# A hybrid decoder layer: the delta rule's inverse on 64x64 blocks in two array quadrants, attention in pairs of heads

## The diff under test

The inverse is built for the two 64x64 diagonal blocks of each head alone, in levels 0 to 5. A matrix of a group is now 128 rows by 4x64 columns: the upper block stands on rows 0 to 63, the lower on rows 64 to 127. A product is two, one in the quadrant of rows and columns 0 to 63 of the array, one in the quadrant of 64 to 127. Level 6 makes only the off-diagonal 64x64 block, and the transposed inverse is then held as XU (the blocks) and OFF (that block beside the lower one), which the products with the values take in halves. Level 0 of the next chunk is moved into level 6 of the current one, so the loop has 24 steps. Copies and subtractions of Y, Z and T are 256 columns instead of 512. Attention goes by pairs of heads: the scores of two heads use the two halves of the array's rows, the weighted values of two heads the two halves of its columns, with one copy out. The key product takes beta on GpSimd ahead of time. Early gates start at gap 1 instead of 9.

```diff
-(M_ID, M_UPPER, M_HEADS, M_CAUSAL, M_SWAP, M_LEVEL) = range(6)
-N_SQ = M_LEVEL + LEVELS
+(M_ID, M_UPPER, M_HEADS, M_CAUSAL, M_SWAP, M_SMALL) = range(6)
+(B_ID, B_UPPER, B_LEVEL) = range(3)
+N_SQ = M_SMALL + 4
...
-STEPS = TB * LEVELS
+STEPS = TB * (LEVELS - 1)
+PAIRS = [(b, m) for b in range(TB) for m in range(H // 2)]
+AT_STEP = [0, 1, 2, 3, 4, 5, 6, 7, 9, 10, 12, 13, 15, 17, 19, 21]
+
+
+def pairs(n, late):
+
+    return [q for q, step in enumerate(AT_STEP) if step == n - late]
+
+
+def heads_of(qs):
+
+    return [2 * q + u for q in qs for u in range(2)]
...
-GATE_GAP = 9
+GATE_GAP = 1
...
-    todo = {1: [("gcb", c + 1)], 2: [("sq", c)], 3: [("kk", c + 1)], 4: [("qk", c + 1)]}.get(lv, [])
+    todo = {1: [("gcb", c + 1)], 2: [("sq", c)], 3: [("kk", c + 1)], 4: [("qk", c + 1)], 6: [("first", c + 1)]}.get(lv, [])
...
+                    E1, E2 = heads(now("E1", c, g)), heads(now("E2", c, g))
+                    pool.wait_ge(s["decay_set"], 4 * c + g + 1)
+                    pool.tensor_tensor(E2, E2, scal("beta", c, g).unsqueeze(2).to_broadcast([P, 4, P]), ALU.mult)\
+                        .then_inc(s["beta_in"], 1)
...
+            def level_mask(c, lv):
+                for g in range(2):
+                    if lv > 2:
+                        pool.wait_ge(product_done, ORDER[("Y", c, lv - 2, g)] + 1)
+                    elif c > 0:
+                        pool.wait_ge(product_done, ORDER[("Y", c - 1, LEVELS - 4 + lv, g)] + 1)
+                    if lv == 1:
+                        pool.wait_ge(s["l_set"], 2 * c + g + 1)
+                    pool.tensor_tensor(blocks(LM(c, lv, g)), heads(now("E2", c, g))[:, :, 0:64], small_mask(B_LEVEL + lv),
+                                       ALU.mult).then_inc(s["lm_set"], 1)
 
             def first_inverse(c):
                 for g in range(2):
-                    dst = heads(XL(c, g))
+                    dst = blocks(XL(c, g))
                     pool.wait_ge(s["l_set"], 2 * c + g + 1)
-                    if c > 0:
-                        pool.wait_ge(product_done, ORDER[("Y", c - 1, LEVELS - 1, g)] + 1)
-                    link(pool.tensor_tensor(dst, heads(now("E2", c, g)),
-                                            sq[:, M_LEVEL, :].unsqueeze(1).to_broadcast([P, 4, P]), ALU.mult))
-                    pool.tensor_tensor(dst, ident.unsqueeze(1).to_broadcast([P, 4, P]), dst, ALU.subtract)\
-                        .then_inc(s["x0_set"], 1)
+                    if c > 1:
+                        pool.wait_ge(product_done, ORDER[("Z", c - 2, LEVELS - 1, g)] + 1)
+                    link(pool.tensor_tensor(dst, heads(now("E2", c, g))[:, :, 0:64], small_mask(B_LEVEL), ALU.mult))
+                    pool.tensor_tensor(dst, small_mask(B_ID), dst, ALU.subtract).then_inc(s["x0_set"], 1)
...
-            value_rows(0)
             decayed_keys(0)
             first_inverse(0)
+            level_mask(0, 1)
+            level_mask(0, 2)
+            value_rows(0)
...
-                    dve.wait_ge(s["decay_set"], 4 * c + g + 1)
-                    for hh in range(4):
-                        hp = slice(hh * P, hh * P + P)
-                        ins = dve.scalar_tensor_tensor(E2[:, hp], bank(name)[:, hp], scal("beta", c, g)[:, hh:hh + 1],
-                                                       E2[:, hp], ALU.mult, ALU.mult)
-                    took(name, ins)
+                    dve.wait_ge(s["beta_in"], 2 * c + g + 1)
+                    took(name, dve.tensor_tensor(E2, bank(name), E2, ALU.mult))
...
-            def scores_of(ms):
-                for m in ms:
-                    _, qb, h = name = ("s",) + ITEMS[m]
-                    b = begin(name)
-                    rw = slice(64 * (h % 2), 64 * (h % 2) + 64)
-                    end(mm(b[:, 0:P * (qb + 1)], QT[rw, h // 2, qb * P:(qb + 1) * P], KT[rw, h // 2, 0:P * (qb + 1)]))
+            def scores_of(qs):
+                for q in qs:
+                    qb, m = PAIRS[q]
+                    b = [begin_at(("s", qb, 2 * m + u), u) for u in range(2)]
+                    both = [mm(b[u][:, 0:P * (qb + 1)], QT[64 * u:64 * u + 64, m, qb * P:(qb + 1) * P],
+                               KT[64 * u:64 * u + 64, m, 0:P * (qb + 1)]) for u in range(2)]
+                    end_pair(both)
...
-            def weigh_values(ms):
-                for m in ms:
-                    _, qb, h = name = ("pv",) + ITEMS[m]
-                    b = begin(name)
-                    taken(("pt", qb, h))
-                    rw = slice(64 * (h % 2), 64 * (h % 2) + 64)
+            def weigh_values(qs):
+                for q in qs:
+                    qb, m = PAIRS[q]
+                    b = begin(("pv", qb, m))
+                    taken(("pt", qb, 2 * m + 1))
                     for k in range(qb + 1):
-                        ins = mm(b[rw, 0:P], V[:, k, h * DH:(h + 1) * DH], PT[m % 2][:, k * P:(k + 1) * P],
-                                 k == 0, k == qb)
+                        for u in range(2):
+                            ins = mm(b[64 * u:64 * u + 64, 0:P], V[:, k, (2 * m + u) * DH:(2 * m + u + 1) * DH],
+                                     PT[u][:, k * P:(k + 1) * P], k == 0, k == qb)
...
-                        ins = mm(hp(b, hh), scal("g", c, g)[:, hh:hh + 1].to_broadcast([P, P]), sq[:, M_UPPER, :])
+                        row = scal("g", c, g)[:, hh:hh + 1].to_broadcast([P, 64])
+                        mm(b[0:64, hh * P:hh * P + P], row, sq[:, M_UPPER, :])
+                        mm(b[64:P, hh * P:hh * P + 64], row, sq[:, M_UPPER, 64:P])
+                        ins = mm(b[64:P, hh * P + 64:hh * P + P], row, sq[:, M_UPPER, 0:64])
...
-            def both_groups(nm, c, at_):
-                tok = slice(c * P, (c + 1) * P)
+            def both_groups(nm, c):
                 b = begin_pair(nm, c)
+                key = lambda g, hh, t0, n: C[64 * g:64 * g + 64, 4 + hh, c * P + t0:c * P + t0 + n]
+                query = lambda g, hh, t0, n: C[64 * g:64 * g + 64, hh, c * P + t0:c * P + t0 + n]
                 for hh in range(4):
-                    ins = [mm(hp(b[g], hh), C[64 * g:64 * g + 64, 4 + hh, tok], C[64 * g:64 * g + 64, at_ + hh, tok])
-                           for g in range(2)]
+                    at_ = hh * P
+                    if nm == "kk":
+                        for g in range(2):
+                            mm(b[g][0:64, at_:at_ + 64], key(g, hh, 0, 64), key(g, hh, 0, 64))
+                            mm(b[g][64:P, at_:at_ + 64], key(g, hh, 64, 64), key(g, hh, 64, 64))
+                        ins = [mm(b[g][64:P, at_ + 64:at_ + P], key(g, hh, 64, 64), key(g, hh, 0, 64)) for g in range(2)]
+                    else:
+                        for g in range(2):
+                            mm(b[g][0:64, at_:at_ + P], key(g, hh, 0, 64), query(g, hh, 0, P))
+                        ins = [mm(b[g][64:P, at_ + 64:at_ + P], key(g, hh, 64, 64), query(g, hh, 64, 64)) for g in range(2)]
                 end_pair(ins)
+
+            def by_halves(b, low, high, rhs):
+                for hh in range(4):
+                    mm(hd(b, hh)[0:64], low(hh)[0:64], hd(rhs, hh)[0:64])
+                    ins = mm(hd(b, hh)[64:P], high(hh), hd(rhs, hh))
+                return ins
+
+            def both_blocks(b, lhs, rhs):
+                for hh in range(4):
+                    for rw in (slice(0, 64), slice(64, P)):
+                        ins = mm(hd(b, hh)[rw], hd(lhs, hh)[rw], hd(rhs, hh)[rw])
+                return ins
+
+            def turn_blocks(name, src):
+                b = begin(name)
+                for hh in range(4):
+                    pe.transpose(hd(b, hh)[0:64], hd(src, hh)[0:64], ident[0:64, 0:64])
+                    ins = mm(hd(b, hh)[64:P], hd(src, hh)[64:P], ident[64:P, 64:P])
+                end(ins)
+
...
-                    for hh in range(4):
-                        ins = mm(hd(b, hh), hp(G[g]["XU"], hh), hd(G[g]["VB"], hh))
-                    end(ins)
+                    end(by_halves(b, lambda hh: hd(XU, hh), lambda hh: hd(OFF, hh), G[g]["VB"]))
...
+                for lv in range(1, LEVELS):
+                    n = step_of(c, lv)
+                    for g in range(2):
+                        b = begin(("Y", c, lv, g))
+                        XU = now("XU", c, g)
+                        taken(("T", c, lv - 1, g) if lv > 1 else ("first", c, g))
+                        if lv < LEVELS - 1:
+                            pe.wait_ge(s["lm_set"], 2 * (c * (LEVELS - 2) + lv - 1) + g + 1)
+                            ins = both_blocks(b, LM(c, lv, g), XU)
+                        else:
+                            for hh in range(4):
+                                ins = mm(hd(b, hh)[0:64], hp(now("E2", c, g), hh)[64:P, 64:P], hd(XU, hh)[64:P])
+                        end(ins)
+                    weigh_values(pairs(n, 2))
...
+                    for g in range(2):
+                        b = begin(("Z", c, lv, g))
```

(141 more changed lines are left out.)

153 lines of the change are left out of this document (55 added, 98 removed).

## The program it belongs to

```python
# attention, 8 heads of 64, 4 blocks of 128 queries; selected keys: top 128 by an indexer's score
s = jnp.einsum('bqhd,bqkhd->bhqk', q_b, k_sel) * att_scale
p = jax.nn.softmax(jnp.where(valid[:, None], s, -jnp.inf), axis=-1)
o = jnp.einsum('bhqk,bqkhd->bqhd', p, v_sel)
...
# gated delta rule, 8 heads of 64, per chunk of tokens
lmat = jnp.where(tri_strict, jnp.einsum('nbhid,nbhjd->nbhij', kb, k) * decay, 0.0)
a_mat = jnp.eye(CHUNK) + lmat
sol = lax.linalg.triangular_solve(a_mat, rhs, left_side=True, lower=True, unit_diagonal=True)
u, w = sol[..., :dv], sol[..., dv:]
a_qk = jnp.einsum('nbhid,nbhjd->nbhij', q, k) * decay
...
v_new = u_i - w_i @ state
o = qg_i @ state + aqk_i @ v_new
state = state * gl_i + kd_i.T @ v_new
```

## Baseline

| what | before |
|---|---|
| time, median of 3 runs | 1097.46 us (1095.2 to 1100.01) |
| time of the profiled execution | 1096.94 us |
| its span | 1095.1 us |
| TensorE matmul busy | 987.2 us (90%) |
| VectorE / ScalarE / GpSimd busy | 522.6 / 315.0 / 183.9 us |
| the chain that ended last | 84% TensorE, 8% VectorE, 3% DMA |
| the loop of 28 steps | from about 381 to about 649 us of the span |
| TensorE busy in 400 to 640 us | 234.7 of 240 us |
| longest wait of TensorE in the loop | 9.48 us, from 511.18 us, on a load of in_w_in |

### Profiler output for the unedited kernel

One profiled execution on the slowest core, in us unless ns is written; L12 is line 12 of the kernel. 1 busy time (PEld: TensorE's weight loads), 2 busy tenths in 40 slices (PEclk: granted clock), 3 DMA queues, 4 the chain that ended last, 5 costly groups with the idle time before them and its releaser, 6 DMA issues.

```text
span 1095.1 us, 12173 instructions
## 1 busy us (share of the span) xinstructions
PE 987.2 (90%) x4307; PEld 523.1 (48%) x4307; DVE 522.6 (48%) x1072; ACT 315.0 (29%) x589; POOL 183.9 (17%) x147
## 2 busy tenths in 40 slices
PE   5999999999999499998999999999996499999970
PEld 1544444643435376776777764444454233333320
DVE  2146635337886678776454445002224534344315
ACT  0510100025443144433334340000223134344332
POOL 0011001000000444244243200000000123333210
PEclk9999999899999799999999999999997599999995
DMA  9965472222200000002000042422904179989305
GB/s 283 370 207 192 136 211 98 79 75 77 77 1 1 0 1 1 1 1 77 1 1 1 1 155 77 157 74 76 321 26 191 42 256 330 317 292 317 108 21 240
DMA packets 94546, 133.97 MB, mean 122 GB/s; under 512 B 11332, under 2 KB 68876, under 8 KB 93976
## 3 DMA queue, kind: packets, MB, share of 16 engines
q1 hardware_dynamic: 86624, 123.33, 33.3%
q0 software_dynamic: 4608, 8.40, 2.2%
q10 hardware_dynamic: 3256, 1.47, 0.5%
HBM read 128.99 MB, written 12.58 MB: 129 GB/s over the span
## 4 chain that ended last, share of the span: by engine, by line
PE 84%; DVE 8%; DMA 3%; ACT 2%; issue 2%; POOL 1%; SPq 0%; ACTq 0%; POOLq 0%; DVEq 0%; PEldq 0%
PE ps L1631 78%; PE ps L1640 3%; DVE IW L1201 2%; PE ps L2012 1%; DVE st L1200 1%; DMA BIG<-in_w_ada 1%; DMA BIG<-in_w_in 1%; PE ps L1799 1%; PE ps L2034 1%; DVE BIG L1600 0%; DVE BIG L1601 0%; DMA BIG<-token_rows 0%; DMA XN<-xs_rows,order 0%; DVE BIG L1595 0%; DVE BIG L1233 0%
## 5 line engine op out<-in xcount | busy, mean ns | idle before, releaser
L1631 PE MATMUL ps<-HT,BIG 128*128 128x512 f32 x656 | 305.1, 606 | 5.6 <-DMA BIG<-in_w_in 3.1
L1631 PE MATMUL ps<-BIG,HT 128*64 (+3 forms) x896 | 239.7, 585 | 7.5 <-ACT HT L971 3.5
L1631 PE MATMUL ps<-BIG 128*128 128x512 f32 (+9 forms) x944 | 208.5, 392 | 12.6 <-DVE BIG L1520 7.7
L1631 PEld LDWEIGHTS ps<-HT,BIG 128*128 128x128 f32 x656 | 118.5, 191 | 148.1 <-issue 139.3
L1631 PEld LDWEIGHTS ps<-BIG 128*128 128x128 f32 (+2 forms) x944 | 114.4, 181 | 97.2 <-issue 85.4
L1631 PEld LDWEIGHTS ps<-BIG,HT 128*64 128x64 f32 (+1 forms) x896 | 88.5, 155 | 142.8 <-issue 142.8
L689 POOL DMA_INDIRECT XN<-xs_rows,order x16 | 18.4, 1151 | 293.6 <-DVEq L1547 224.2
L1056 DVE SCALAR_TENSOR_TENSOR IW<-BIG,ccol,IW 128x256 f32<-128x256 f32 x112 | 54.3, 485 | 4.0
L699 POOL DMA_INDIRECT token_rows<-XN,home x16 | 41.5, 2592 | 78.4 <-DVE XN L1573 48.0
L1376 DVE TENSOR_TENSOR BIG<-BIG,ps 128x512 f32<-128x512 f32 x16 | 11.0, 686 | 87.2 <-PE ps L1631 86.8
L1631 PEld LDWEIGHTS ps<-X,BIG 128*128 128x128 f32 x352 | 45.1, 204 | 9.6 <-issue 5.6
(11 more groups left out here) (290 smaller groups left out, 1135.3 us busy)
## 6 DMA issues: line engine op xcount, KB each, us to landing
BIG<-in_w_ada SPq DMA_DIRECT2D x24, 1024.0 KB, 6.2
BIG<-in_w_in SPq DMA_DIRECT2D x12, 2048.0 KB, 9.2
BIG<-in_w_expert_gate SPq DMA_DIRECT2D x16, 1024.0 KB, 5.8
BIG<-in_w_expert_up SPq DMA_DIRECT2D x16, 1024.0 KB, 9.4
BIG<-in_w_expert_down SPq DMA_DIRECT2D x16, 1024.0 KB, 7.6
BIG<-in_w_out SPq DMA_DIRECT2D x2, 2048.0 KB, 8.3
BIG<-token_rows SPq DMA_DIRECT2D x4, 1024.0 KB, 8.0
X<-in_x SPq DMA_DIRECT2D x2, 1024.0 KB, 13.8
```

The lines of the kernel that those rows point to most:

```text
L1631: return pe.matmul(o, a, b, start=first, stop=last)
```

## On the chip

The kernel now needs 6.7% more time.

| | before | after |
|---|---|---|
| time, median of 6 runs | 1096.4 us (1095.13 to 1100.61) | 1168.52 us (1165.65 to 1176.32) |
| time / span of the profiled execution | 1096.94 / 1095.1 us | 1173.5 / 1171.6 us |
| TensorE matmul busy | 987.2 us | 1068.9 us |
| matmul instructions | 4307 | 5779 |
| VectorE / ScalarE / GpSimd busy | 522.6 / 315.0 / 183.9 us | 493.1 / 303.1 / 150.3 us |

The changed kernel is slower: the ratio is 1.0665, with a 95% interval of 1.0634 to 1.0695. Three engines have less to do, and TensorE has 82 us more. Everything up to 380 us is nearly the same in both traces. The last instructions of the turns T start at 640.5 us before and at 700.0 us after.

A forecast was written before the change was run, and what follows sets the result against it. TensorE was taken to bound the loop, 268 us for 28 steps. It would lose some 56 us, not all of it time; two thirds were taken, 38 us less, giving 1059 us, with a range of 1036 to 1086 us.

The forecast's parts named there:

- The transposes become three times as many instructions of a third of the cost, no gain.: Transposes of the inverse on TensorE: three times as many instructions, each at a third of the cost, so no gain.
- Key, query, decay and value products nearly cancel: TensorE's key, query, decay and value products: their gains and losses nearly cancel, so almost no change in TensorE's time.
- The inverse's Y and Z: Inverse products Y and Z on TensorE: 98 us for 768 instructions become 62 us for 1408 at 44 ns, 36 less.
- Attention in pairs: Attention on TensorE: weighted values, 21.3 us for 160, lose 10.6 us in column pairs; scores in row pairs save about 10.
- Waits appear: Loop steps with top-k rounds: 8.8 us per step against some 8 us of VectorE work, so waits appear.
- The 9 us wait for gate weights stays: In the loop: the wait for gate weights, 9 us, remains after the change.
- The way to the other side that was named: Products in two quadrants of one bank don't overlap, about 80 ns each; kernel near 1137 us; slower by over 0.5%: 0.07.

## Looking back

### Why the prediction was wrong

The prediction was 1059 us (1036 to 1086), faster with a chance of 0.86; measured were 1168.5 us.

The main cause is the turn, the transposed copy of the inverse after each level. On blocks it was written as a transpose of the upper block and a product of the lower one, in alternation, and each change from one to the other costs TensorE some 0.13 us. A turn of both groups went from 1.04 to 3.41 us, 24 times, and behind most of these turns the clock of TensorE fell to half. With the transposes alone replaced by products with the identity, the changed kernel took 1078.1 us instead of 1168.5 us, which is 1.3% below the kernel before (ratio 0.9866, interval 0.9804 to 0.9927). With the same instructions in another order, four transposes and then four products, a turn of both groups took 1.89 us and the kernel 1104.8 us; that is 1.52 us less for twelve changes fewer, 0.13 us each.

- **The step that failed: "The transposes become three times as many instructions of a third of the cost, no gain."** The third of the cost is the price in a run of one kind. The forecast was about 25 us for all turns, as before; they took 24 * 3.41 = 82 us at full clock. The same work by products of one kind took 29.6 us, so the price of a block instruction was right, and the neighbour was what was left out. Alternating a transpose and a product on full 128x128 matrices costs nothing (0.33 us a pair, the sum of both, the kernel at 1105.0 us), and alternating them on 64x64 blocks of one quadrant costs as much as across quadrants (0.43 us a pair). So it is neither the kind alone nor the quadrant.
- Why a change of kind costs time on blocks and not on the full array, the runs don't show. The Trainium skill has a rule that would explain both, in TensorEngine Tiling (Array Packing), section Key Properties: "Changing tiling mode (not just tile) drains the TensorE". In the section Restrictions of the same page, column tiling disables the transpose mode for float32 input. So the small transpose and the 64x64 product beside it would stand in different modes, while 128x128 ones share a mode. The traces agree with that rule: 0.43 us a pair on blocks, 0.33 us on the full array although it has four times the elements, and a 64x64 product beside a 128x64 one at 129 ns an instruction, against 77 ns when each of the two shapes stands together. The traces don't name the mode, so this part is argued and not shown.
- **The clock, not in the sum at all.** From 380 to 720 us the granted clock was 0.81 instead of 0.99. With the turns by products it was 0.96, with transposes and products grouped 0.91, with the two kinds alternating in the upper quadrant alone 0.92. One instruction of a gate product of 512 columns cost 94.2 / 130 = 725 ns instead of 551 ns, 23 us on these 130 alone. Replacing the transposes took 90 us off, while the turns themselves account for about 24 * (3.41 - 1.15) = 54 us (1.15 us for 32 block instructions of one kind). The other 36 us are a difference and not measured apart; they went together with the clock, and stay below half of the roughly 100 us that left half rate in that stretch. That the order of the instructions moves the clock is shown: the same instructions grouped raised it from 0.81 to 0.91, and falls within 1 us of a turn that began at full clock went from 16 of 22 to 1 of 22. What in the alternating turns makes it fall is not shown. More changes in one quadrant left it where it was, and with all turns by products it still fell four times between 380 and 650 us, three of them during or right behind alternating products of 64x64 and 128x64.
- **"Key, query, decay and value products nearly cancel": missed.** New values and outputs went from 15.4 to about 8 * 4.13 = 33 us (64x64 and 128x64 products in alternation), and the decay products from 7.9 to 16.1 us, as each is now written as three smaller ones. With the four upper halves ahead of the four lower ones the new values took 2.45 us instead of 4.13 us. In the kernel's time that gave only 3.4 us, within the runs' spread, as TensorE then waited longer for other engines, while its clock was no higher (0.95 against 0.96).
- **The inverse's Y and Z: right.** A product of both groups was forecast at 32 instructions of 44 ns, 1.4 us, instead of 1.95 us and took 1.15 us. The turns and the clock used this gain up.
- **Attention in pairs: right.** Scores of two heads over 512 keys take 1.13 us, as those of one head did (1.12 us), and the weighted values of two heads over three key blocks take 0.88 us, as those of one head did (0.87 us). In sum the weighted values fell from 21.3 us to 12.3 us with the turns by products, 9.0 us of the 10.6 that were forecast. Weighted values of a head and a product of the inverse before, then the product and the weighted values of two heads after:

```profile
544.21 0.87 PE L1631 MATMUL ps<-BIG 128*64 128x128 f32 x6
...
545.97 1.95 PE L1631 MATMUL ps<-X,BIG 128*128 128x128 f32 x16
...
586.50 1.15 PE L1677 MATMUL ps<-X,BIG 64*64 64x64 f32 x32
587.58 0.88 PE L1677 MATMUL ps<-BIG 128*64 128x128 f32 x12
```

- **"Waits appear" on VectorE: not in the changed kernel**, where TensorE was busy for 336 of 340 us and VectorE had less to do in a window than before. They appeared once the turns were cheap: with all turns by products TensorE waited 5.7 us for VectorE and 3.8 us for ScalarE's copies in the loop.
- **"The 9 us wait for gate weights stays": misread, and it didn't stay.** The 9.48 us are the length of the transfer in the chain. TensorE itself stood idle for 3.1 us of them, and in the changed kernel it didn't wait for a load in the loop at all. The line of the chain and the line of TensorE's waits before:

```profile
511.18 9.48 DMA BIG<-in_w_in
...
PE ps L1631 <- DMA BIG<-in_w_in: 3.1, 1, 3.1
```

- **The way to the other side that was named**, quadrants that don't overlap, at 80 ns an instruction, is not what happened: block products in alternating quadrants cost 38 to 46 ns. Its 1137 us lie 31 us below the measured time, on the right side of the kernel before but by another mechanism.

The rest of the change bears out the sign of the forecast, not its size: with all turns by products, and the four upper halves of the value products ahead of the four lower ones, the kernel took 1074.7 us, against 1059 us.

### What to carry to other kernels

A price per instruction, read from a run of one kind and shape, holds only in such a run. When small blocks are packed into parts of the array, see what stands next to each instruction: put all of one shape and kind together, and turn small blocks by products with the identity rather than by transposes among products. Two instructions whose latencies add up in the timeline (0.17 and 0.26 us between starts where 0.04 us was expected) show that they don't overlap, though the engine counts as busy all the time. Look at the granted clock of the same window before the busy times are compared. Take what a transfer costs an engine from that engine's waits: the transfer's length in the chain is not its idle time.

### What the runs showed of the hardware

- Float32 products of 64x64 blocks in alternating quadrants cost 38 to 39 ns an instruction (37.6 us for 992; 29.6 us for 768); in one quadrant their starts lie 0.05 to 0.06 us apart; in alternation with 128x64 products an instruction costs 129 ns, and 77 ns with each shape together.
- Transposes of 64x64 blocks in a row start 0.06 to 0.08 us apart. A transpose and a 64x64 product (two instructions) take 0.43 us when the two alternate, some 0.13 us for each change of kind, and in one quadrant as well as across two. On 128x128 the pair takes 0.33 us, no more than in runs of one kind.
- An engine that is 99% busy (336 of 340 us) was granted 0.81 of its clock, and in 16 of 22 turns of 3.41 us it fell to half before their end or within 1 us behind it (a product of 1.13 us took 1.71 us). With the same instructions grouped it did so in 1 of 22 turns, and the clock was 0.91.
